# Post-norm of a two-block transformer kernel: three small operations for the root's correction, and the first token tile summed in two halves

## The edit

The mean square plus epsilon comes from ScalarE (`S_YM`), and both mean operations on VectorE go. The factor -0.5 (-0.25 where the branch is halved) moves into the multiply by the gain, so the correction is `(y*y*m - 3) * y`. Where j < 5 the first tile is added in two halves, as the second was, and TensorE's transposes of the first tile wait for its halves one by one.

```diff
         S_YR = sm(2)
+        S_YM = sm(2)
...
-        X_PART = {1: 1, 2: 3, 3: 5, 4: 6, 5: 7, 7: 8, 8: 9}
+        X_PART = {1: 1, 2: 3, 3: 5, 4: 7, 5: 9, 7: 11, 8: 13}
...
-                elif g == 0 and t and n != 6:
-                    pe.wait_ge(x_part, X_PART[n])
+                elif g == 0 and n != 6:
+                    pe.wait_ge(x_part, X_PART[n] + t)
...
                     act.activation(s_(S_YSQRT + t), s_(S_YSQ + 2 * t + 1), ACT.Sqrt, bias=s_(S_YB + t), scale=1.0 / D)\
                         .then_inc(y_sqrt, 1)
+                    act.activation(s_(S_YM + t), s_(S_YSQ + 2 * t + 1), ACT.Identity, bias=s_(S_YB + t), scale=1.0 / D)\
+                        .then_inc(y_sqrt, 1)
...
-                m, y, t1 = s_(S_TMP), s_(S_TMP + 32), s_(S_TMP + 64)
+                y, t1 = s_(S_TMP + 32), s_(S_TMP + 64)
...
                         dve.wait_ge(y_ssq, 4 * j + 2 * t + h + 1)
-                        dve.tensor_tensor(xn[:, t, h * WID:(h + 1) * WID], ps[:, 2 * t + h, :], g_post[:, h * WID:(h + 1) * WID],
-                                          ALU.mult).then_inc(y_gained, 1)
-                        if h == 0:
-                            link(dve.tensor_scalar(m, s_(S_YSQ + 2 * t), 1.0 / D, EPS, ALU.mult, ALU.add))
-                    link(dve.scalar_tensor_tensor(m, s_(S_YSQ + 2 * t + 1), 1.0 / D, m, ALU.mult, ALU.add))
-                    dve.wait_ge(y_sqrt, 2 * j + t + 1)
+
+                        dve.scalar_tensor_tensor(xn[:, t, h * WID:(h + 1) * WID], ps[:, 2 * t + h, :], -0.5 * post,
+                                                 g_post[:, h * WID:(h + 1) * WID], ALU.mult, ALU.mult).then_inc(y_gained, 1)
+                    dve.wait_ge(y_sqrt, 4 * j + 2 * t + 1)
                     link(dve.reciprocal(y, s_(S_YSQRT + t)))
-                    link(dve.tensor_tensor(t1, y, y, ALU.mult))
-                    link(dve.scalar_tensor_tensor(t1, t1, -0.5 * post, m, ALU.mult, ALU.mult))
-                    dve.scalar_tensor_tensor(s_(S_YR + t), t1, 1.5 * post, y, ALU.add, ALU.mult).then_inc(y_rstd, 1)
+                    dve.wait_ge(y_sqrt, 4 * j + 2 * t + 2)
+                    link(dve.tensor_scalar(t1, y, y, s_(S_YM + t), ALU.mult, ALU.mult))
+                    dve.scalar_tensor_tensor(s_(S_YR + t), t1, -3.0, y, ALU.add, ALU.mult).then_inc(y_rstd, 1)
...
-                    elif t == 0:
-                        dve.scalar_tensor_tensor(x_res[:, t, :], xn[:, t, :], s_(S_YR + t), x_res[:, t, :], ALU.mult, ALU.add)\
-                            .then_inc(x_ready, 1)
                     else:
```

## The computation

```python
def rms_norm_2(x, g):
    y = x * lax.rsqrt(jnp.mean(x * x, axis=-1, keepdims=True) + EPS)
    return y * g

for layer in range(2):
    f = swiglu(rms_norm_2(h, ffn1_pre_g[layer]), ...)
    h = h + 0.5 * rms_norm_2(f, ffn1_post_g[layer])
    hn = rms_norm_2(h, mix_pre_g[layer])
    m = recurrent_block(hn, ...) if layer < 1 else forgetting_attention(hn, ...)
    h = h + rms_norm_2(m, mix_post_g[layer])
    f = swiglu(rms_norm_2(h, ffn2_pre_g[layer]), ...)
    h = h + 0.5 * rms_norm_2(f, ffn2_post_g[layer])
```

## Where the time went without the edit

| what | value |
|---|---|
| median of 3 runs | 1476.67 us (1476.19 to 1477.9) |
| profiled execution: its own time / span | 1476.47 / 1474.6 us |
| PE busy | 1440.5 us (98%) |
| DVE busy | 1159.4 us (79%) |
| ACT busy | 834.9 us (57%) |
| granted TensorE clock | 0.999 |
| chain that ended last, by engine | PE 88%, DVE 6%, ACT 3%, issue 1% |

### Profiler output for the unedited kernel

One profiled execution on the slowest core, in us unless ns is written; L12 is line 12 of the kernel. 1 busy time (PEld: TensorE's weight loads), 2 busy tenths in 40 slices (PEclk: granted clock), 3 DMA queues, 4 the chain that ended last, 5 costly groups with the idle time before them and its releaser, 6 DMA issues.

```text
span 1474.6 us, 23230 instructions
## 1 busy us (share of the span) xinstructions
PE 1440.5 (98%) x8146; PEld 1243.7 (84%) x8146; DVE 1159.4 (79%) x2087; ACT 834.9 (57%) x1294; POOL 41.5 (3%) x64
## 2 busy tenths in 40 slices
PE   8999999999989999999999999999999999999997
PEld 6787889899978888878788888888888888888886
DVE  5995568888878878785979888767787876688786
ACT  7576554788765444467874444546444465644443
POOL 5100000000002000000000000000000000000000
PEclk9999999999999999999999999999999999999999
DMA  9755343899987766652447666455666632377661
GB/s 269 204 152 176 129 137 110 302 338 343 341 273 192 217 186 193 176 170 82 129 125 221 184 198 186 144 178 181 196 188 185 193 116 92 115 212 201 181 195 52
DMA packets 261547, 275.00 MB, mean 186 GB/s; under 512 B 10832, under 2 KB 210816, under 8 KB 261472
## 3 DMA queue, kind: packets, MB, share of 16 engines
q1 hardware_dynamic: 258496, 268.45, 59.5%
q0 software_dynamic: 2976, 5.58, 1.5%
HBM read 272.86 MB, written 1.06 MB: 186 GB/s over the span
## 4 chain that ended last, share of the span: by engine, by line
PE 88%; DVE 6%; ACT 3%; issue 1%; DMA 0%; SPq 0%; DVEq 0%; ACTq 0%
PE ps L805 17%; PE ps L719 16%; PE ps L721 16%; PE ps L720 16%; PE ps L807 10%; PE ps L808 3%; PE ps L1482 1%; DVE xT_both L2390 1%; DVE w_lo L2347 1%; ACT w_hi L1754 1%; PE ps L1396 1%; PE ps L1643 1%; PE ps L1340 1%; ACT xT_both L1763 0%; ACT sq L1880 0%
## 5 line engine op out<-in xcount | busy, mean ns | idle before, releaser
L2347 DVE TENSOR_TENSOR w_lo<-raw,w_hi 128x1024 fp32r<-128x1024 f32 (+3 forms) x311 | 369.1, 1214 | 50.1 <-ACT w_hi L1754 47.5
L1754 ACT ACTIVATE w_hi<-raw 128x1024 fp32r<-128x1024 f32 (+3 forms) x311 | 315.2, 1049 | 29.9 <-PE ps L721 26.2
L1820 ACT ACTIVATE w_hi<-raw 128x1024 fp32r<-128x1024 f32 x198 | 208.9, 1058 | 114.5 <-PE ps L721 102.7
L2352 DVE TENSOR_TENSOR w_lo<-raw,w_hi 128x1024 fp32r<-128x1024 f32 x198 | 235.9, 1219 | 0.0
L805 PE MATMUL ps<-xT_both,w_hi 128*128 128x512 f32 x840 | 211.5, 391 | 0.0
L1815 ACT ACTIVATE hid_sil<-hid_sil 128x256 f32<-128x256 f32 x92 | 38.4, 418 | 268.7 <-DVE hid_sil L2416 240.5
L805 PEld LDWEIGHTS ps<-xT_both,w_hi 128*128 128x128 f32 x840 | 157.8, 188 | 31.6
L719 PE MATMUL ps<-w_hi,hid_hi 128*128 128x512 f32 x440 | 173.6, 395 | 2.8 <-DVE hid_lo L2990 2.7
L721 PE MATMUL ps<-w_hi,hid_lo 128*128 128x512 f32 x440 | 172.0, 391 | 0.0
L720 PE MATMUL ps<-w_lo,hid_hi 128*128 128x512 f32 x440 | 171.6, 390 | 0.0
L807 PEld LDWEIGHTS ps<-xT_both,w_lo 128*128 128x128 f32 x960 | 131.0, 190 | 9.4
(11 more groups left out here) (474 smaller groups left out, 2587.6 us busy)
## 6 DMA issues: line engine op xcount, KB each, us to landing
raw<-in_ffn_w_gate_dram SPq DMA_DIRECT2D x88, 512.0 KB, 4.2
raw<-in_ffn_w_up_dram SPq DMA_DIRECT2D x88, 512.0 KB, 5.3
raw<-in_ffn_w_down_dram SPq DMA_DIRECT2D x88, 512.0 KB, 4.2
raw<-in_w_in_dram SPq DMA_DIRECT2D x40, 512.0 KB, 4.9
raw<-in_w_gate_dram SPq DMA_DIRECT2D x40, 512.0 KB, 5.0
raw<-in_w_up_dram SPq DMA_DIRECT2D x40, 512.0 KB, 5.4
raw<-in_w_down_dram SPq DMA_DIRECT2D x40, 512.0 KB, 5.1
raw<-in_rg_w_in_dram SPq DMA_DIRECT2D x16, 512.0 KB, 4.2
```

The lines of the kernel that those rows point to most:

```text
L1754: act.activation(w_hi[0:parts, i % RING, 0:cols], raw[0:parts, i % RING, 0:cols], ACT.Copy)\
L1820: act.activation(w_hi[:, s, :], raw[:, s, :], ACT.Copy).then_inc(hi_done, 1)
L2347: dve.tensor_tensor(w_lo[0:parts, s, 0:cols], raw[0:parts, s, 0:cols], w_hi[0:parts, s, 0:cols].bitcast(F32), ALU.subtract).then_inc(lo_do ...
L2352: dve.tensor_tensor(w_lo[:, s, :], raw[:, s, :], w_hi[:, s, :].bitcast(F32), ALU.subtract)\
```

## On the chip

New time over old: 0.9973, so close to no change.

| | before | after |
|---|---|---|
| median of 8 runs | 1476.72 us (1476.19 to 1477.9) | 1473.02 us (1472.62 to 1473.67) |
| ratio, 95% interval | | 0.9973 (0.9964 to 0.9982) |
| profiled execution: its own time / span | 1476.47 / 1474.6 us | 1473.67 / 1471.9 us |
| DVE busy | 1159.4 us | 1157.2 us |
| ACT busy | 834.9 us | 837.1 us |

A forecast was written before the change was run, and what follows sets the result against it. Kernel taken as bound by TensorE (98% busy), which waits in six post-norm calls; five times 0.62 plus 0.76 make 3.9 us, lowered to 3.5 for TensorE's order: 1473.2 us, range 1471.6 to 1475.4.

The forecast's parts named there:

- VectorE's row sets the calls, so what leaves it is gained: In each of six post-norm calls TensorE waits while VectorE works through both tiles; second-tile operations removed give 0.56 us.
- The two mean operations free 0.37 us in the second tile: Post-norm, second tile: removing the first mean operation gives 0.18 us and the second 0.19, all in VectorE's row.
- The first mean operation of the first tile sits in a wait and frees nothing: Post-norm, first tile: this operation sat in a 0.30 us wait for ScalarE; only the other two removed operations give 0.38.
- Merging the separate square (`y*y`) into the next operation frees 0.19 us a tile: Post-norm correction on VectorE: the separate square goes away, claimed to free 0.19 us from start to start.
- The multiply by the gain, with the constant folded in, costs 0.06 us more on three of four halves, 0.18 a call: Post-norm multiply on VectorE becomes a fused operation: at most 0.1 us more on three of four, taken as 0.06, 0.18 in all.
- Every inner call saves the same 0.62 us: Each of the five post-norm calls before the last: 0.56 + 0.38 - 0.14 - 0.18 = 0.62 us saved.
- Earlier transposes of the first tile help little, as the row through both tiles ends last: TensorE's first-tile transposes in a post-norm call: starting earlier helps little, since VectorE's row ends last; no size given.
- Summing the first tile in halves costs 0.14 us a call: First tile's sum on VectorE, inner calls: 1.42 instead of 1.28 us, a cost of 0.14; the last call was already halved.
- VectorE won't wait for ScalarE's mean: Post-norm: ScalarE's mean starts while VectorE's second multiply still runs, so no wait for it was expected.
- The rival that had both tiles wait some 0.5 us: VectorE waits for ScalarE's mean, fused multiply costs 0.1 us more; each call loses about 0.1 us, 1477.4 us; slower: 0.04.
- Some of the 3.9 us is lost in TensorE's order after a call: After the post-norm calls, TensorE's order loses some of the summed 3.9 us, so the forecast gain is 3.5 us.

## Review

### Why the prediction was right, and which of its steps were not

The main cause: in each post-norm VectorE works through both token tiles in one sequence of operations (its row), and taking the two mean-square operations of each tile out of that row gave most of the 3.70 us. With the mean alone put back on VectorE and the rest of the change kept, the gain over the kernel before fell to 0.85 us (0.92 by the traces), so the mean's move is 2.7 to 2.85 us of it. With the first tile summed whole again and the rest of the change kept, the gain was 3.44 us; with only the sum in halves put into the kernel before, it was 0.22 us, which the runs can't tell from nothing.

- **VectorE's row sets the calls, so what leaves it is gained.** Right for three of the six calls. In those that the row sets from end to end (the third, the fourth and the last) ScalarE's first square to VectorE's sum of the second tile took 6.96, 6.96 and 7.09 us before, and 6.29 in all three after.
- **The two mean operations free 0.37 us in the second tile.** Right: with the mean put back on VectorE, the second tile of the last call took 0.39 us longer, from its first multiply to its sum.
- **The first mean operation of the first tile sits in a wait and frees nothing.** Nearly: with the mean back on VectorE the first tile's sum came 0.26 us later (3.33 after the first square against 3.07), of which the second mean operation is 0.18. Of the other 0.08 the last call shows 0.06 directly: the second multiply began 0.29 us after the reading of ScalarE's sum of squares began, with the mean operation ahead of it, and 0.23 without; why is not shown.
- **Merging the separate square (`y*y`) into the next operation frees 0.19 us a tile.** Mis-sized. The operation that goes took 0.19 from start to start, but the merged one takes 0.27 us where the one it replaces took 0.16, so 0.08 is left: with only the mean put back, the first tile's sum came 0.08 us sooner than before the change (3.33 against 3.41).
- **The multiply by the gain, with the constant folded in, costs 0.06 us more on three of four halves, 0.18 a call.** Mis-sized, the other way: it costs nothing. The median is 0.691 us against 0.692 for the plain multiply. The 0.71 us that the estimate began from was half the time from the start of a pair of half sums to its end, and the 0.61 beside it a step from start to start, so unlike things were compared. The misses of these last three steps nearly cancel (0.22 too much gain, 0.18 too much cost, 0.08 left out): 0.62 - 0.22 + 0.18 + 0.08 = 0.66, where the third and fourth call gave 0.68 and 0.67.
- **Every inner call saves the same 0.62 us.** This step failed. The five gave 0.78, 0.35, 0.68, 0.67 and 0.35. In the second and the fifth, TensorE finishes the second tile's last half late and VectorE waits for ScalarE's square of it, 0.25 and 0.16 us before the change, 0.46 and 0.37 after. All that is saved ahead of that wait is lost in it; only 0.35 us is gained: the second mean operation (0.19), the merged square (0.08) and again a second multiply that begins sooner after the reading (0.07). The wait already stood in the trace of the kernel before.
- **Earlier transposes of the first tile help little, as the row through both tiles ends last.** Right for the four other calls that the halves touch, wrong for the first call. There TensorE waited for the first tile's sum, as the chain below shows, and the transposes of the second tile came behind its own matmuls (L1545), not behind VectorE. The sum in halves, put alone into the kernel before, gave 0.49 us there. The change with the first tile summed whole gave 0.33, as much as the first tile's sum came sooner (3.41 us after the first square before, 3.07 then).
- **Summing the first tile in halves costs 0.14 us a call.** Right where the row sets the call: put alone into the kernel before, it cost 0.13 us in the third and in the fourth.
- **VectorE won't wait for ScalarE's mean.** Right: the merged operation, which reads the mean, starts 0.19 us after the reciprocal does, as the next operation of the row would. The rival that had both tiles wait some 0.5 us was also added up wrongly: with that wait and 0.1 us on three halves, an inner call would lose 0.5 us, not 0.1, and the time would be about 1479.5 us, not 1477.4. Neither cost appeared.
- **Some of the 3.9 us is lost in TensorE's order after a call.** It wasn't: the gains of the six calls sum to 3.63 us, and the medians differ by 3.70. What made the sum of 3.9 too high were the two waiting calls (0.54 us less than forecast) against the first, third and fourth (0.27 more) and the last (0.04 more). That the forecast of 3.5 us came so near to 3.70 is therefore in part luck: the 0.4 taken off for TensorE's order stood in for the two waiting calls, and the sizes that were off cancelled.

The first call in the chain of waits that ended last, before the change (start us, us, what):

```profile
626.95 1.29 DVE x_res L2568
628.24 0.04 issue
628.29 1.16 PE ps L749 x8
629.45 0.86 PE ps L729 x4
630.31 2.04 PE ps L1545 x8
632.36 0.45 PE ps L749 x4
```

and after it:

```profile
627.78 0.86 PE ps L730 x4
628.64 1.00 PE ps L750 x8
629.65 0.87 PE ps L730 x4
630.51 1.93 PE ps L1546 x8
```

Before, the transposes (L749) follow VectorE's sum of the first tile (L2568). After, the chain in this stretch is TensorE alone: the transposes (L750) come straight behind the matmuls that only keep it busy (L730), and no engine is waited for. So nothing more is to be gained from VectorE in this stretch. The 0.78 us is about the sum of the parts measured alone (0.33 + 0.49 = 0.82). Whether fewer of the matmuls that only keep TensorE busy would give more is not tested. The Trainium skill says in "Perfetto Trace Analysis", section "Optimizing Scalar/DVE Operations", that where Vector isn't saturated but causes bubbles on another engine, breaking up its instructions may let the work end sooner. The traces agree for this one call, where the split gave 0.49 us; in the third and fourth the same split cost 0.13 us, as the second tile behind it in VectorE's row ends later.

### What to carry to other kernels

In a row of dependent operations on one engine, even an operation on a single column cost 0.18 to 0.2 us here from start to start (0.31 with two scalars read from memory), so a handful of them repeated in every layer is worth moving to an engine that has time at that moment, if its result is there before it is needed. Before one gain is multiplied by the number of calls, read each call's own last wait: here two calls of six had a wait for another engine in the middle of the row, and only what lies behind such a wait counted (0.35 us where the others gave 0.67 to 0.80). Splitting an operation to release another engine early paid here only in the call where that engine really waited for it (0.49 us), and cost 0.13 us in each call where the splitting engine's own later work came last.

### What the runs showed of the hardware that had not been expected

The durations of four operations, by the rows of single lines (duration ns, least/median/largest, first and last start, forms). Two of the kernel before:

```profile
L2550 DVE TENSOR_TENSOR xn<-ps,g_post x24: 682/692/694, 624.3 to 1469.2; 128x512 f32<-128x512 f32 x24
```
```profile
L2558 DVE SCALAR_TENSOR_TENSOR small<-small x12: 159/159/159, 626.6 to 1470.3; 128x1 f32<-128x1 f32 x12
```

and two of the kernel after:

```profile
L2555 DVE SCALAR_TENSOR_TENSOR xn<-ps,g_post x24: 679/691/694, 625.2 to 1466.7; 128x512 f32<-128x512 f32 x24
```
```profile
L2560 DVE TENSOR_SCALAR small<-small x12: 271/273/276, 627.0 to 1467.5; 128x1 f32<-128x1 f32 x12
```

A multiply of PSUM by an SBUF tile takes the same time with a constant factor folded in (691 against 692 ns). A one-column operation with two scalars that are read from memory (`y` and the mean, one value for each partition) takes 273 ns, where the one-column operation with a constant and two columns from memory takes 159. They differ in the operation too, so what of the 114 ns the scalars cost is not shown.

On ScalarE the added mean cost less than its duration. The timeline of the last call's first tile after the change:

```profile
1463.45 0.29 ACT L1887 ACTIVATE small<-small 128x1 f32<-128x1 f32 x1
...
1463.65 0.28 ACT L1889 ACTIVATE small<-small 128x1 f32<-128x1 f32 x1
...
1463.84 0.58 ACT L1881 ACTIVATE sq<-ps 128x512 f32<-128x512 f32 x1
```

Each lasts 0.28 to 0.29 us, but they start 0.20 apart, and the next square starts 0.39 us after the root, where it was 0.29 before (1465.70 - 1465.41): the mean took 0.10 us of ScalarE's row. The mean overlaps with the root before it and with the square behind it, while before the change the root and the square hardly overlapped; why is not shown. "ScalarE: Activation LUTs" of the Trainium skill, section "What ACT_TABLE_LOAD costs", says that ACTIVATEs back to back overlap by about 93 ns; the trace agrees for the root and the mean, with 0.29 us of duration and a start 0.20 later, but not for the root and the square before the change, with 0.29 us of duration and a start 0.29 later.
